# A depthwise convolution as banded matmuls: four token phases and nine shifts, against eight phases and five shifts

## What was changed

The tokens are sorted by eight phases, and a group is 16 channels by 8 phases. A group then needs five shifts of 160 columns, and there are 128 groups in a layer; two groups share a PSUM bank and one signal. The matrices of two groups are built by one instruction from taps in bf16 (a table of 5,120 numbers a partition instead of 2,304, loaded by GpSimd's queue with a cast, instead of by SyncE's queue in f32), multiplied with a mask whose 8x8 blocks are ones. The shuffles take 8 DMAs for a pair in each direction instead of 16, with as many bytes. ScalarE's evictions are twice as many, of half the columns. In the retention layers the output projection reads its rows as they lie and writes PSUM permuted, and two masks are replaced by a comparison with zero.

```diff
-NPH = 4
-NTAP = 9
-SEGW = 72
-LPAD = 4
-SEGM = 64
+NPH = 8
+CG = 128 // NPH
+NGR = 2048 // CG
+NTAP = 5
+LPAD = 2
+SEGM = SEG // NPH
+SEGW = SEGM + 2 * LPAD
...
+    put("band", np.kron(np.eye(CG), np.ones((NPH, NPH))))
...
-    w = np.zeros((2, NPH, 32, 64, NTAP, NPH), np.float32)
+    w = np.zeros((2, CG, NPH, NGR, NTAP, NPH), np.float32)
     for s in range(NPH):
         for f in range(NPH):
             for j in range(NTAP):
-                k = 4 * j + s - f - 1
+                k = NPH * j + s - f - 1
                 if 0 <= k < KW:
-                    w[:, s, :, :, j, f] = np.asarray(dw[:, k], np.float32).reshape(2, 64, 32).transpose(0, 2, 1)
-    return w.reshape(2, 128, 64 * NTAP * NPH)
+                    w[:, :, s, :, j, f] = np.asarray(dw[:, k], np.float32).reshape(2, NGR, CG).transpose(0, 2, 1)
+    return w.reshape(2, 128, NGR * NTAP * NPH)
...
+        C = AR[:, 0:16 * T].rearrange("p (r f c t) -> p r f c t", r=8, f=NPH, c=2)
+        DG = [AR[:, 20480 + i * 5120:20480 + (i + 1) * 5120] for i in range(2)]
+        DGM = [d.rearrange("p (g j m) -> p g j m", g=NPH, j=NTAP) for d in DG]
+        DGQ = [d.rearrange("p (q x c f) -> p q x c f", q=4, c=CG, f=NPH) for d in DG]
+        UP = [WB[i][:, 0:2880].rearrange("p (f c s m) -> p f c s m", f=NPH, c=2, s=NSEG) for i in range(2)]
+        UPF = [WB[i][:, 0:2880].rearrange("p (f w) -> p f w", f=NPH) for i in range(2)]
+        U8 = [AR[:, 30720 + i * 2880:30720 + (i + 1) * 2880].rearrange("p (g c s m) -> p g c s m", g=NPH, c=2, s=NSEG) for i in range(2)]
+        U8F = [AR[:, 30720 + i * 2880:30720 + (i + 1) * 2880].rearrange("p (g w) -> p g w", g=NPH) for i in range(2)]
+        YF = [y.rearrange("p (g w) -> p g w", g=NPH) for y in (ARF[:].bitcast(BF16)[:, 5120:7680], TFS[:].bitcast(BF16)[:, 0:2560])]
+        Y8 = [y.rearrange("p g (c w) -> p g c w", c=2) for y in YF]
         CWO = [AR[:, 20480 + i * 2048:22528 + i * 2048] for i in range(8)]
-        TAPS = ARF[:, 0:64 * NTAP * NPH]
+        TAPS = ARF[:].bitcast(BF16)[:, 0:NGR * NTAP * NPH]
...
-            a, w = 128 * bi, BLKS[bi][1] // 4
-            return C[:, ct, :, a:a + w]
+            a, w = BLKS[bi][0] // NPH, BLKS[bi][1] // NPH
...
@@ -431,15 +434,15 @@
 
             def conv_dw(l, ct):
                 c, sl = ct % 2, ct // 2 % 2
-                for g in range(4):
-                    py = claim(("y", l, ct, g), ring=CONV)
-                    pyv = py[:, :YW].rearrange("p (s m) -> p s m", s=NSEG)
-                    q.wait_ge(dve_done, ("dg", l, ct, g))
-                    q.wait_ge(u4_in[sl], ("u4", l, ct // 2))
-                    for j in range(NTAP - 1):
-                        e.matmul(pyv, lhsT=DGM[c][:, g, j, :], rhs=U4[sl][:, c, g, :, j:j + SEGM], start=(j == 0), stop=False)
-                    j = NTAP - 1
-                    e.matmul(pyv, lhsT=DGM[c][:, g, j, :], rhs=U4[sl][:, c, g, :, j:j + SEGM], start=False, stop=True).then_inc(*pe_done.mark(("y", l, ct, g)))
+                for gq in range(4):
+                    py = claim(("y", l, ct, gq), ring=CONV)
+                    q.wait_ge(dve_done, ("dg", l, ct, gq))
+                    q.wait_ge(u8_in[sl], ("u8", l, ct // 2))
+                    for g in (2 * gq, 2 * gq + 1):
+                        pyv = py[:, (g % 2) * YW:(g % 2 + 1) * YW].rearrange("p (s m) -> p s m", s=NSEG)
+                        for j in range(NTAP):
+                            last = e.matmul(pyv, lhsT=DGM[c][:, g, j, :], rhs=U8[sl][:, g, c, :, j:j + SEGM], start=(j == 0), stop=(j == NTAP - 1))
+                    last.then_inc(*pe_done.mark(("y", l, ct, gq)))
...
                 q.wait_ge(act_done, ("z", l, h, min(2 * bi + 1, 4)))
-                pov = po[:, :n].rearrange("p (f t m) -> p f t m", t=tb - ta, m=32)
+                pov = po[:, :n].rearrange("p (f t m) -> p t f m", f=NPH, m=CG)
                 for c in range(3):
-                    e.matmul(pov, lhsT=w[:, c], rhs=chunks_of(V[h % 2][:, ta:tb, c * 128:(c + 1) * 128]), start=(c == 0), stop=False)
-                e.matmul(pov, lhsT=w[:, 3], rhs=chunks_of(V[h % 2][:, ta:tb, 384:512]), start=False, stop=True).then_inc(*pe_done.mark(("o", l, h, ft, bi)))
+                    e.matmul(pov, lhsT=w[:, c], rhs=V[h % 2][:, ta:tb, c * 128:(c + 1) * 128].rearrange("p t (f m) -> p t f m", m=CG), start=(c == 0), stop=False)
+                e.matmul(pov, lhsT=w[:, 3], rhs=V[h % 2][:, ta:tb, 384:512].rearrange("p t (f m) -> p t f m", m=CG), start=False, stop=True).then_inc(*pe_done.mark(("o", l, h, ft, bi)))
...
@@ -689,7 +692,7 @@
                     to, of = HT[:, kt, t0:t0 + n], TF[kt % 4][:, :n]
                 else:
                     to = chunks_of(HT[:, kt, t0:t0 + n].rearrange("p (t i) -> p t i", i=128))
-                    of = TF[kt % 4][:, :n].rearrange("p (f t m) -> p f t m", t=n // 128, m=32)
+                    of = TF[kt % 4][:, :n].rearrange("p (f t m) -> p f t m", t=n // 128, m=CG)
                 e.activation(out=to, in_=of, func=AF.Identity, bias=sh, scale=1.0).then_inc(*act_done.mark(("ht", l, bi, kt)))
...
             def conv_evict(l, j, ct):
                 c, sl = ct % 2, ct // 2 % 2
-                for g in range(4):
-                    q.wait_ge(pe_done, ("y", l, ct, g))
+                for gq in range(4):
+                    q.wait_ge(pe_done, ("y", l, ct, gq))
                     if ct >= 4:
                         q.wait_ge(c_in[sl], ("c", l, ct // 2 - 2))
-                    e.activation(out=Y4[sl][:, c, g, :], in_=ps[banks.where[("y", l, ct, g)]][:, :YW], func=AF.Identity,
-                                 bias=prm("dwb", j * 64 + ct * 4 + g, 1), scale=1.0).then_inc(*act_done.mark(("free", ("y", l, ct, g))))
+                    for g in (2 * gq, 2 * gq + 1):
+                        last = e.activation(out=Y8[sl][:, g, c, :], in_=ps[banks.where[("y", l, ct, gq)]][:, (g % 2) * YW:(g % 2 + 1) * YW], func=AF.Identity,
+                                            bias=prm("dwb", j * NGR + ct * NPH + g, 1), scale=1.0)
+                    last.then_inc(*act_done.mark(("free", ("y", l, ct, gq))))
...
-            def conv_band(l, ct, g):
+            def conv_band(l, ct, gq):
                 if ct >= 2:
-                    q.wait_ge(pe_done, ("y", l, ct - 2, g))
-                q.wait_ge(dve_done, "id32")
+                    q.wait_ge(pe_done, ("y", l, ct - 2, gq))
+                q.wait_ge(dve_done, "band")
                 q.wait_ge(taps_in, l)
-                w = TAPS[:, (ct * 4 + g) * 36:(ct * 4 + g + 1) * 36]
-                e.tensor_tensor(out=DGM[ct % 2][:, g].rearrange("p j (f c) -> p (j f) c", c=32), in0=ID32[:].unsqueeze(1).broadcast_to([128, 36, 32]),
-                                in1=w.unsqueeze(2).broadcast_to([128, 36, 32]), op=ALU.mult).then_inc(*dve_done.mark(("dg", l, ct, g)))
+                w = TAPS[:, (ct * 4 + gq) * 80:(ct * 4 + gq + 1) * 80].rearrange("p (x f) -> p x f", f=NPH)
+                e.tensor_tensor(out=DGQ[ct % 2][:, gq], in0=BAND[:].rearrange("p (c f) -> p c f", c=CG).unsqueeze(1).broadcast_to([128, 2 * NTAP, CG, NPH]),
+                                in1=w.unsqueeze(2).broadcast_to([128, 2 * NTAP, CG, NPH]), op=ALU.mult).then_inc(*dve_done.mark(("dg", l, ct, gq)))
...
                 if ct >= 4:
-                    q.wait_ge(u4_in[sl], ("u4", l, ct // 2 - 2))
-                to = UP[sl][:, c, :, segments(bi), LPAD:LPAD + SEGM]
+                    q.wait_ge(u8_in[sl], ("u8", l, ct // 2 - 2))
+                to = UP[sl][:, :, c, segments(bi), LPAD:LPAD + SEGM]
...
-                u = UP[ct // 2 % 2][:, ct % 2]
+                u = UP[ct // 2 % 2][:, :, ct % 2]
...
                 q.wait_ge(act_done, ("e2", l, h))
-                e.tensor_tensor(out=E1, in0=E1, in1=prm("mge"), op=ALU.mult)
-                e.tensor_tensor(out=E2, in0=E2, in1=prm("mle"), op=ALU.mult).then_inc(*dve_done.mark(("m2", l, h)))
+                e.scalar_tensor_tensor(out=E1, in0=prm("dneg"), scalar=0.0, in1=E1, op0=ALU.is_equal, op1=ALU.mult)
+                e.scalar_tensor_tensor(out=E2, in0=prm("dpos"), scalar=0.0, in1=E2, op0=ALU.is_equal, op1=ALU.mult).then_inc(*dve_done.mark(("m2", l, h)))
...
+                if l > 0:
+                    q.wait_ge(dve_done, ("pt", l - 1, H - 1, 4))
+                e.dma_start(out=TAPS, in_=cdw_d[j], max_dma_last_dim=4096).then_inc(*taps_in.mark(l))
...
             def conv_wo(l, j, ft):
                 q.wait_ge(pe_done, ("y", l, 15, 3))
-                if ft == 7:
-                    q.wait_ge(c_in[0], ("c", l, 6))
                 e.dma_start(out=CWO[ft], in_=cwout_d[j, ft], max_dma_last_dim=4096).then_inc(*cwo_in[ft].mark(l))
...
             def conv_layer(l, j):
-                if l > 0:
-                    q.wait_ge(dve_done, ("pt", l - 1, H - 1, 4))
-                else:
-                    q.wait_ge(ada0_in[3], "w")
-                e.dma_start(out=TAPS, in_=cdw_d[j]).then_inc(*taps_in.mark(l))
...
-                        for g in range(4):
```

(58 more changed lines are left out.)

## The program it belongs to

```python
D_MODEL, D_INNER, CONV_K = 1024, 2048, 31

def conv_mixer(h, w_in, dw, dw_b, ln_g, ln_b, w_out):
    a, b, g = jnp.split(h @ w_in, 3, axis=-1)
    u = a * jax.nn.sigmoid(b)
    u = lax.conv_general_dilated(
        u, dw[:, None, :].astype(u.dtype), window_strides=(1,),
        padding=[(CONV_K // 2, CONV_K // 2)],
        dimension_numbers=('NWC', 'WIO', 'NWC'),
        feature_group_count=D_INNER) + dw_b
    u = jax.nn.silu(layer_norm(u, ln_g, ln_b))
    return (u * jax.nn.silu(g)) @ w_out
```

## The kernel as it stood

| what | value |
|---|---|
| time, median of 3 (lowest to highest) | 1758.93 us (1748.75 to 1809.58) |
| the profiled execution: its own time, and its span | 1748.75 us, 1748.6 us |
| spans of the eight cores | 1728.6 to 1748.6 us, mean granted clock 0.972 to 0.984 |
| busy: PE, PE's weight loads, DVE, ACT, POOL | 91%, 49%, 59%, 48%, 10% |
| chain of waits that ended last | PE 69%, DVE 9%, DMA 7%, ACT 6%, issue 6%, SyncE's queue 3% |
| HBM traffic | 203.32 MB read, 47.19 MB written |

### Profiler output for the unedited kernel

One profiled execution on the slowest core, in us unless ns is written; L12 is line 12 of the kernel. 1 busy time (PEld: TensorE's weight loads), 2 busy tenths in 40 slices (PEclk: granted clock), 3 DMA queues, 4 the chain that ended last, 5 costly groups with the idle time before them and its releaser, 6 DMA issues.

```text
span 1748.6 us, 29357 instructions; the slowest of 8 cores (1728.6 to 1748.6 us)
## 1 busy us (share of the span) xinstructions
PE 1598.4 (91%) x9496; PEld 851.3 (49%) x9496; DVE 1024.4 (59%) x1878; ACT 839.5 (48%) x1601; POOL 169.4 (10%) x285
## 2 busy tenths in 40 slices
PE   1799998998999899998979999999899999999995
PEld 0356665453544455444435565554455454444452
DVE  1466454793456566664866464559636466656586
ACT  1622223674545644456482222257624745564744
POOL 3001111110000000001200111102000000010000
PEclk8799999999999999998999999999999999999998
DMA  9567674556035551635914776647600726264143
GB/s 201 114 112 132 130 143 86 90 90 121 1 49 169 85 147 32 148 85 126 179 25 76 129 131 133 115 82 110 136 1 1 184 51 153 72 141 113 49 110 121
DMA packets 134596, 182.45 MB, mean 104 GB/s; under 512 B 16048, under 2 KB 63152, under 8 KB 133936
## 3 DMA queue, kind: packets, MB, share of 16 engines
q0 software_dynamic: 58656, 92.29, 34.7%
q1 hardware_dynamic: 75792, 88.28, 15.7%
HBM read 203.32 MB, written 47.19 MB: 143 GB/s over the span
## 4 chain that ended last, share of the span: by engine, by line
PE 69%; DVE 9%; DMA 7%; ACT 6%; issue 6%; SPq 3%; DVEq 0%; POOL 0%; ACTq 0%; POOLq 0%
PE ps L429 14%; PE ps L518 12%; PE ps L440 7%; PE ps L497 6%; PE ps L509 6%; PE ps L594 5%; PE ps L569 3%; DVE TF L1098 3%; DMA XT<-xT 2%; DVE AR L1044 2%; PE ps L430 2%; SPq L1428 2%; PE ps L519 2%; PE ps L595 2%; DMA ADA<-rwout 2%
## 5 line engine op out<-in xcount | busy, mean ns | idle before, releaser
L518 PE MATMUL ps<-WB,HT 128*128 128x512 bf16 x1120 | 273.4, 385 | 9.7 <-ACT AR L884 4.3
L429 PE MATMUL ps<-HT,WA 128*128 128x512 bf16 (+1 forms) x1260 | 263.3, 351 | 12.7 <-ACT HT L693 8.4
L1049 DVE SCALAR_TENSOR_TENSOR XT<-ps,MOD,XT 128x512 f32<-128x512 f32 (+1 forms) x240 | 150.5, 657 | 121.8 <-PE ps L499 76.1
L429 PEld LDWEIGHTS ps<-HT,WA 128*128 128x128 bf16 x1260 | 123.2, 99 | 122.6 <-issue 24.3
L518 PEld LDWEIGHTS ps<-WB,HT 128*128 128x128 bf16 x1120 | 109.6, 99 | 145.2 <-issue 21.7
L1004 DVE TENSOR_TENSOR WB<-ps,FST 128x512 bf16<-128x512 f32 (+1 forms) x96 | 57.7, 602 | 193.5 <-ACT FST L709 193.5
L440 PE MATMUL ps<-AR 128*128 128x320 bf16 x1024 | 163.4, 304 | 6.6 <-DMA AR<-WB 6.6
L990 DVE TENSOR_TENSOR AR<-ID,ARF 128x1152 bf16<-128x1152 bf16 x128 | 164.9, 1353 | 2.1 <-PE ps L442 0.5
L709 ACT ACTIVATE FST<-ps 128x512 f32<-128x512 f32 (+1 forms) x96 | 50.5, 526 | 225.7 <-PE ps L430 220.2
L497 PE MATMUL ps<-AR 128*128 128x512 bf16 (+1 forms) x720 | 143.0, 352 | 1.8 <-DVE TF L1100 1.8
L485 PE MATMUL ps<-HT,WA 128*128 128x512 bf16 (+1 forms) x672 | 136.3, 343 | 3.2 <-ACT TB L778 2.1
(11 more groups left out here) (194 smaller groups left out, 2621.9 us busy)
## 6 DMA issues: line engine op xcount, KB each, us to landing
st<-FST SPq DMA_DIRECT2D x160, 256.0 KB, 2.5
WA<-cwin POOLq DMA_DIRECT2D x92, 256.0 KB, 5.3
WB<-rwvg POOLq DMA_DIRECT2D x16, 1024.0 KB, 11.2
AR<-WB SPq DMA_DIRECT2D x256, 45.0 KB, 4.4
ADA<-adaw POOLq DMA_DIRECT2D x32, 256.0 KB, 5.8
FST<-adaw POOLq DMA_DIRECT2D x32, 256.0 KB, 5.8
AR<-cwout POOLq DMA_DIRECT2D x16, 512.0 KB, 6.2
WA<-rwqk POOLq DMA_DIRECT2D x32, 256.0 KB, 6.4
```

The costliest lines, as they stand in the source:

```text
L429: e.matmul(pa[:, :n], lhsT=w[:, kt, :], rhs=HT[:, kt, t0:t0 + n], start=(kt == 0), stop=False)
L518: e.matmul(pv[:], lhsT=HT[:, kt, t * 128:(t + 1) * 128], rhs=wv[:, kt, :], start=(kt == 0), stop=False)
L1049: e.scalar_tensor_tensor(out=XT[:, ft, t0:t0 + n], in0=pbank(key)[:, :n], scalar=MODS[l][:, 16 + ft, cond_of(bi):cond_of(bi) + 1], in1=XT[ ...
```

## Expected

TensorE was taken to bound the convolution stage: 1750 less 67 for columns, plus 2 for evictions and 6 for last-pair waits, gave 1691 us. It predicted 1692 us, 8 times in 10 between 1674 and 1728.

## Timing with the edit

New time over old: 0.9609, so faster.

| what | before | after |
|---|---|---|
| time, median of 4 (lowest to highest) | 1755.39 us (1748.75 to 1809.58) | 1684.02 us (1681.28 to 1914.28) |
| ratio after/before | | 0.9609, 95% interval 0.9575 to 0.9642 |
| the profiled execution: its own time, and its span | 1748.75 us, 1748.6 us | 1685.02 us, 1683.5 us |
| first convolution matmul to the first sum, layer 0 and layer 2 | 196.8 and 195.3 us | 164.7 and 164.1 us |
| TensorE waits for the shuffle of the last pair, layer 0 and layer 2 | 4.1 and 2.5 us | 6.2 and 5.3 us |

The high times of both kernels are disturbed executions, which the ratio leaves out. The kernel is faster by 3.9%, and the gain lies in the two stretches of the third row: 32.1 and 31.2 us, 63.3 of the 65.1 us between the spans. Outside them the largest difference, 2.4 us, is in layer 0 just ahead of the first convolution matmul.

What follows compares the result with a forecast made beforehand.

Steps and rivals of the forecast that it cites:

- The saving on TensorE: Convolution matmuls: ten of 160 columns in 0.72 us replace nine of 320 in 1.25 us, saving 67 us over two layers.
- weight loads do not limit: Convolution matmuls: from transposes of 128 columns at a 56 ns step, 160 columns were expected to take 72 ns.
- The evictions: ScalarE's evictions of convolution results: two of 160 columns take 0.8 us against TensorE's 0.72, costing about 1 us a layer.
- The wait of the last pair: Each convolution layer's last pair, with no other work over its shuffle: TensorE waits 3 us more a layer.
- VectorE's faster building is off the path: VectorE's building of the convolution matrices: its speedup was given no share in the forecast time.
- The sum: Whole kernel: 1750 - 67 + 2 + 6 = 1691 us.
- a larger table of taps lands before its use: Loading of the convolution taps: the larger table arrives in time, with no cost in the forecast.
- The way to the slower side: Shuffles outlast a pair's 24 us and permuted writes cost over 20 us: about 1800 us; slower by over 2% had chance 0.07.

## Looking back

### Why the prediction was right, and where it missed

The main cause is the number of columns that TensorE has to stream: 1600 instead of 2880 for each 32 channels, which took 69 us off its matmuls. The forecast was 1692 us (from a sum of 1691, 59 us less than a before of 1750); the median is 1684.02 us, ratio 0.9609.

- **The saving on TensorE** was forecast as 0.53 us for each of 128 banks, 67 us (0.53 x 128 is 68), from a step of 72 ns for a matmul of 160 columns against 139 ns for one of 320. The trace has 71 ns, so 5.00 - 2.83 = 2.17 us for each of 32 channel tiles, 69 us in all. Read from transposes of 128 columns, the forecast that weight loads do not limit was right. Two runs isolate the columns: the kernel before with five of its nine matmuls took 1696.33 us where the kernel before took 1746.43, and the kernel after with nine matmuls instead of five took 1741.97 on the same chip, 0.9967 of before where the kernel after has 0.961. It is not the number of matmuls, which rose from 1152 to 1280.
- **The evictions** were forecast to be slower than TensorE (0.8 us for two against 0.72) and to cost 2 us. Eight take 2.75 us, 0.69 for two against 0.71: they cost nothing. The term was mis-sized because one instruction's length was added up where the next begins before it ends: the mean of one is 391 ns, and one comes every 344. The 2 us had no working behind them either: 0.08 us for each of 128 banks would have been 10.
- **The wait of the last pair** was forecast to grow by 3 us a layer, and grew by 2.1 and 2.8. SyncE's queue issues the eight DMAs over 7.25 us; with sixteen DMAs again, of the same bytes and packets, it took 11.13 us, the wait rose from 6.2 to 8.8 us, and the kernel stood at 0.9644 of before instead of 0.9608. The forecast left open whether eight larger DMAs are issued faster than sixteen; they are. For the 3.7 us behind the last issue the DMA engines were full (share 1.04), where in the kernel before they stood at 0.30 for 1.4 us, so the moving of bytes probably has a part in the wait; no run isolates it.
- **"VectorE's faster building is off the path"** is the step that failed. It was off the path in the kernel before, where four builds took 5.16 us beside 5.0 us of matmuls and the trace had one wait of 1.9 us for it. Beside 2.83 us of matmuls builds of that length are not: with the mask in f32 a build took 1484 ns, TensorE waited ten times for a bank behind the builds (9.6 us) and 2.9 us ahead of the second pair, and the kernel stood at 0.9707 of before, 17 us above the kernel after. The bf16 operands are what let the saving on TensorE arrive whole. That the forecast of the time held in spite of this is luck: the change brought the faster build along, and four builds take 3.02 us beside TensorE's 3.00. The Trainium skill, page "VectorE: DVE Perf Modes", section "Mode 2×_1P — pack two bf16 into one 32-bit read", says that two results a cycle need 16-bit types and neighbouring elements; by that rule, the trace agrees: 1280 elements took 816 ns with both operands in bf16 and 1484 ns with one in f32.
- **The sum**: 69 saved, 5 more at the last pairs, 2 less ahead of the second pair make 66, and the spans differ by 65.1 us. The forecast had 59, 7 less: 2 too little in the saving, 1 too much in the last pairs' waits, 2 for evictions that cost nothing, and 2 for the wait that went. That a larger table of taps lands before its use held: VectorE's builds have no idle time before them in the kernel after.
- **The way to the slower side** (shuffles too slow for a pair's period, and permuted writes to PSUM that slow the retention layers' projection by a fifth) did not come. A pair's two shuffles of eight DMAs each hold SyncE's queue for 11 to 14.4 us of the pair's 24, and the projection's matmuls took 100.2 to 102.6 us with permuted writes, 100.2 to 101.6 without.

### What to carry to other kernels

Where one engine streams columns without a gap, count its columns: here a matmul with a weight load of its own took 56, 71 and 139 ns for 128, 160 and 320 columns, which is its columns at 2.4 GHz and 3 to 6 ns more. Then ask of every engine beside it whether its work for one step still fits into the shorter step, small instructions queued behind large ones above all: four builds in 5.7 us beside 3 us of matmuls took back a quarter of the gain (17 of 68 us). At the place that has no cover, count the DMA instructions and not only the bytes: 16 instead of 8 cost 6 us over two such places.

### What the runs showed of the hardware that was not expected

- After a wait of 6.2 us TensorE ran at half its clock for 2.4 us or more (granted clock 0.50 from 256.8 to 259.2 us), so that forty matmuls took 4.55 us instead of 3.00. In the kernel of five of nine matmuls a wait of 7.5 us was followed by 5.2 us at 0.50. At the last pairs the matmuls behind such a wait took 1.6 us longer in the kernel before (waits of 4.1 and 2.5 us), 1.55 and 1.9 us in the kernel after (6.2 and 5.3 us), and 2.4 us in that one.
- SyncE's queue issued the 16 DMAs of a pair's `u` (45 KB each) in 10.1 to 12.5 us, and the 8 DMAs of 90 KB in 5.4 to 7.25 us (each layer's first pair left out): 0.63 to 0.78 and 0.68 to 0.91 us each. A DMA of twice the bytes, in packets of the same size, cost an eighth more to issue on the mean (0.79 against 0.70 us).
- VectorE's multiplication by a mask whose innermost run is 8 elements, with the other operand repeated over the dimension outside it, took 816 ns for 1280 elements with both operands in bf16, against 1484 ns with the mask in f32.
